# Two attention heads at a time in the row and column halves of TensorE, and the mLSTM gates in four column groups

**Profile.** How to read it: one execution, slowest core, us unless ns; L and a number is a source line. 1 busy time by engine, 2 the same in 40 slices (tenths; PEclk the granted TensorE clock), 3 DMA queues, 4 the chain that set the end, 5 groups by cost and what they waited for, 6 DMA issues and landing times.

```text
span 2790.7 us, 28425 instructions
## 1 busy us (share of the span) xinstructions
PE 2509.1 (90%) x10929; PEld 1896.7 (68%) x10929; DVE 1398.6 (50%) x2194; ACT 996.8 (36%) x1583; POOL 1100.5 (39%) x592
## 2 busy tenths in 40 slices
PE   5988868979999899887898898996999999999997
PEld 2767435747888677744575677784787667888886
DVE  4899954576556339994406543314211557203322
ACT  2224446243323333534534232324222445422233
POOL 1436532533444535642353343453433211444443
PEclk8999989979999999988998899998999999999998
DMA  6522100625566232210032243332222110243331
GB/s 204 182 87 83 57 15 1 217 70 181 183 196 194 91 107 83 79 64 1 16 121 91 91 141 125 118 99 83 61 61 78 27 30 10 91 128 99 91 106 46
DMA packets 157975, 265.70 MB, mean 95 GB/s; under 512 B 27793, under 2 KB 35473, under 8 KB 157841
## 3 DMA queue, kind: packets, MB, share of 16 engines
q1 hardware_dynamic: 149488, 249.53, 28.7%
q10 hardware_dynamic: 8352, 14.35, 1.5%
HBM read 255.46 MB, written 8.39 MB: 95 GB/s over the span
## 4 chain that ended last, share of the span: by engine, by line
PE 69%; DVE 20%; ACT 5%; issue 2%; DMA 2%; POOL 2%; SPq 0%; DVEq 0%; ACTq 0%
PE bank L627 20%; PE bank L628 19%; PE bank L629 19%; DVE bank L1830 7%; PE bank L923 2%; PE bank L736 2%; DVE acc L1860 2%; DVE gemv_acc L1680 1%; PE bank L903 1%; PE bank L911 1%; DMA w_raw<-in_w_ada 1%; DVE y L1747 1%; DVE den L1769 1%; PE bank L904 1%; DVE acc L1857 1%
## 5 line engine op out<-in xcount | busy, mean ns | idle before, releaser
L2212 POOL TENSOR_TENSOR w_lo<-w_raw,w_hi 128x1024 fp32r<-128x1024 f32 x344 | 820.1, 2406 | 1095.2 <-ACT w_hi L1081 1094.6
L627 PE MATMUL bank<-h_hi,w_lo 128*128 128x512 f32 x1728 | 703.1, 407 | 74.0 <-DVE h_lo L1722 22.2
L628 PE MATMUL bank<-h_lo,w_hi 128*128 128x512 f32 x1728 | 687.0, 398 | 0.0
L629 PE MATMUL bank<-h_hi,w_hi 128*128 128x512 f32 x1728 | 685.1, 396 | 0.0
L1081 ACT ACTIVATE w_hi<-w_raw 128x1024 fp32r<-128x1024 f32 x344 | 344.1, 1041 | 877.7 <-PE bank L629 661.1
L627 PEld LDWEIGHTS bank<-h_hi,w_lo 128*128 128x128 f32 x1728 | 332.1, 192 | 168.3 <-issue 83.2
L629 PEld LDWEIGHTS bank<-h_hi,w_hi 128*128 128x128 f32 x1728 | 333.0, 193 | 72.4
L628 PEld LDWEIGHTS bank<-h_lo,w_hi 128*128 128x128 f32 x1728 | 333.7, 193 | 68.1 <-issue 3.1
L1830 DVE SCALAR_TENSOR_TENSOR bank<-a_pad,params,bank 128x512 f32<-128x512 f32 x406 | 276.6, 749 | 2.1
L627 PE MATMUL bank<-f_hi,w_lo 128*128 128x512 f32 x512 | 203.0, 397 | 4.4 <-DVE f_lo L1948 1.9
L628 PE MATMUL bank<-f_lo,w_hi 128*128 128x512 f32 x512 | 201.6, 394 | 0.0
(11 more groups left out here) (295 smaller groups left out, 3651.9 us busy)
## 6 DMA issues: line engine op xcount, KB each, us to landing
w_raw<-in_w_in SPq DMA_DIRECT2D x144, 512.0 KB, 3.7
w_raw<-in_w_ff SPq DMA_DIRECT2D x128, 512.0 KB, 4.2
w_raw<-in_w_ada SPq DMA_DIRECT2D x96, 512.0 KB, 4.5
w_raw<-in_w_out SPq DMA_DIRECT2D x32, 512.0 KB, 3.9
w_raw<-in_w_mod SPq DMA_DIRECT2D x24, 512.0 KB, 5.5
x_spill<-x_all ACTq DMA_DIRECT2D x3, 2048.0 KB, 9.1
x_old<-x_spill ACTq DMA_DIRECT2D x2, 2048.0 KB, 11.0
w_raw<-in_w_out_attn SPq DMA_DIRECT2D x8, 512.0 KB, 3.6
```

Source lines behind the costliest of these rows:

```text
L627: pe.e.matmul(ps, w_lo[t][:, c0:c0 + P], hi, start=first, stop=False, skip_group_check=True)
L628: pe.e.matmul(ps, w_hi[t][:, c0:c0 + P], lo, start=False, stop=False, skip_group_check=True)
L629: return pe.e.matmul(ps, w_hi[t][:, c0:c0 + P], hi, start=False, stop=last, skip_group_check=True)
L2212: pool.e.tensor_tensor(w_lo[t][:, place], raw[s][:, 0:size], w_hi[t][:, place].bitcast(F32), ALU.subtract).then_inc(raw_free[s], 1)
```

**Starting point.**

| | us |
|---|---|
| median of 3 runs | 2792.39 (2790.54 to 2800.6) |
| the profiled execution, its own time | 2792.14 |
| its span in the trace | 2790.7 |
| TensorE busy | 2509.1 (90%) |
| VectorE busy | 1398.6 (50%) |
| GpSimd busy | 1100.5 (39%) |
| ScalarE busy | 996.8 (36%) |
| granted TensorE clock, mean | 0.941 of full speed |

**Computes.**

```python
# first block, in the mixer, for each of two layers: 8 gates per token
qkv = jnp.moveaxis(jnp.concatenate([q, k, v], -1).reshape(B, T, H, 3 * Dh), 2, 3).reshape(B, T, 3 * D_MLSTM)
gates = qkv @ w_gates + b_gates          # (512 x 3072) @ (3072 x 8)
ig, fg = gates[..., :H], gates[..., H:]  # H = 4
lf = jax.nn.log_sigmoid(fg)              # both go to the mLSTM recurrence

# second block: 16 heads of 64, 512 tokens as 8 rows x 64 columns, window 8 x 16, 256 context keys
s_nb  = einsum('bqhd,bpqjhd->bqhpj', q_r, k_win) * scale + bias
s_ctx = einsum('bqhd,bchd->bqhc', q_r, k_ctx) * scale
p = softmax(concatenate([s_nb, s_ctx], -1))
out = einsum('bqhpj,bpqjhd->bqhd', p_nb, v_win) + einsum('bqhc,bchd->bqhd', p_ctx, v_ctx)
y_b = (silu(z_b) * out) @ w_out_attn     # g_b, z_b: slices of h @ w_in
```

**Modification.** A unit of the attention is now a pair of heads and 16 grid columns, 32 units in all. Scores of the two heads stand beside each other in the program, one on rows 0 to 63 and one on rows 64 to 127 of the array, into two banks; values likewise on the two column halves of one bank. VectorE and ScalarE do the same instructions as before, two heads side by side, except that the copy of the result takes 128 partitions once per pair. The `g_b` product is made tile by tile (one bank held instead of four, both weight blocks needed from the start), 24 of its steps before the attention, 24 among its units and the last 16 behind it; before it was 24 and 40. The gates' matmuls write to four groups of 32 columns, one for each mLSTM head, so that sums over heads are made afterwards by a selecting matmul, one for the forget gates (as before) and one new one for the input gates.

```diff
+PAIR = (slice(0, A_DIM), slice(A_DIM, 2 * A_DIM))
 # gates
-  mm = pe.e.matmul(ps[0:8, :], wg[:, 2 * s + m, 8 * hd:8 * hd + 8], qkv[s, hd, m][:, :],
-                   start=(s, m, hd) == (0, 0, 0), stop=(s, m, hd) == (2, 1, HEADS - 1))
+  mm = pe.e.matmul(ps[32 * hd:32 * hd + 32, :], wg[:, 2 * s + m, :], qkv[s, hd, m][:, :],
+                   start=(s, m) == (0, 0), stop=(s, m) == (2, 1))
...
-  pe.e.matmul(ps[0:4, :], ident[0:8, 4:8], g8[:, :], start=True, stop=True).then_inc(
+  pe.e.matmul(ps[0:4, :], gate_sel[:, HEADS:], gates_sb[:, :], start=True, stop=True).then_inc(
       banks.close(("forget", l)), 1)
+  ps = banks.take(("input", l), (row_step, (l, "c")))
+  pe.e.matmul(ps[0:4, :], gate_sel[:, 0:HEADS], gates_sb[:, :], start=True, stop=True).then_inc(
+      banks.close(("input", l)), 1)
...
 # attention on TensorE
+def attention_scores(u):
+    e2, i = work[u]
+    ps = [banks.take(("scores2", u, t), (p_e, (u, t, 1))) for t in range(2)]
...
+    for t, part in enumerate(PAIR):
+        pe.e.matmul(ps[t][:, 0:NB], q2[e2][part, i * P:(i + 1) * P], kv[part], start=True, stop=True)
+    for t, part in enumerate(PAIR):
+        pe.e.matmul(ps[t][:, NB:], q2[e2][part, i * P:(i + 1) * P], kc[part, e2, :], start=True,
+                    stop=True).then_inc(banks.close(("scores2", u, t)), 1)
...
+def attention_values(u):
...
+    for k in range(4):
+        for t, part in enumerate(PAIR):
+            col = slice(P * e2 + A_DIM * t, P * e2 + A_DIM * t + A_DIM)
+            vk = vw[:, 2 * i + k, col] if k < 2 else vc[:, k - 2, col]
+            m = pe.e.matmul(ps[part, i * P:(i + 1) * P], vk, prt[2 * (u % 2) + t][:, k * P:(k + 1) * P],
+                            start=k == 0, stop=k == 3)
...
+def tile_steps(key, group, rhs, bank, drained):
+    feed.both(key, group)
+    blocks = [(key, group, kh) for kh in range(2)]
+    for blk in blocks:
+        block_ready(blk)
+    for m in range(4):
+        n = 4 * group + m
+        ps = banks.take(bank(n), drained(n))
+        for k in range(DT):
+            hi, lo, ready = rhs(k)
+            pe.wait_ge(*ready)
+            mm = three(ps[:, :], slot_of[blocks[k // 4]], 512 * (k % 4) + P * m, hi, lo, k == 0, k == DT - 1)
...
+            yield
+    feed.prefetch()
...
-    for n in range(len(work) + 3):
-        if n < len(work):
-            attention_scores(n)
-        if 0 <= n - 2 < len(work):
-            attention_turn(n - 2)
-        if 0 <= n - 3 < len(work):
-            attention_values(n - 3)
-        next(filler, None)
+    for u in range(len(work) + 3):
+        if u < len(work):
+            attention_scores(u)
+        if u % 4 < 3 and u < len(work):
+            next(filler)
+        if 0 <= u - 2 < len(work):
+            attention_turn(u - 2)
+        if 0 <= u - 3 < len(work):
+            attention_values(u - 3)
...
-work = [(hd, i) for hd in range(A_HEADS) for i in range(N_CH)]
+work = [(e2, i) for e2 in range(A_HEADS // 2) for i in range(N_CH)]
...
 # VectorE, the same instructions for t = 0 and t = 1 in turn
+def attention_max(u):
+    for step in range(3):
+        for t in range(2):
...
+            if step == 0:
+                dve.e.reduce_max(top, ps[:, NB:], AX.X).then_inc(top_step.mark(u, t, 0), 1)
+            elif step == 1:
...
+                dve.wait_ge(*bias_ready.at(hd, v))
...
+                dve.e.tensor_tensor_reduce(prob[:, 0:NB], ps[:, 0:NB], bias[t][:, v, :], 1.0, top, ALU.add,
+                                           ALU.max, neg).then_inc(top_step.mark(u, t, 1), 1)
+            else:
+                dve.e.tensor_scalar(neg, neg, -1.0, None, ALU.mult).then_inc(p_max.mark(u, t), 1)
```

More of the change, by code:

```diff
@@ L255, in build @@
         rowmax, rowsum, c_col = misc[:, 8:16], misc[:, 16:48], misc[:, 48:64]
-        gate_bias = [par2[0:8, 96 + l:97 + l] for l in range(DEPTH)]
+        gate_bias = [par2[:, 96 + l:97 + l] for l in range(DEPTH)]
+        gate_sel = at("gate_select", 103, [P, 2 * HEADS], part=456)
         width = [0]
@@ L300, in build @@
         x_old = at("x_old", 60, [P, DT, T])
-        g8 = at("gates", 75, [8, T])
+        gates_sb = at("gates", 75, [P, T])
         row_t, row_lf, row_ones = (at(n, s, [4, T]) for n, s in (("row_t", 96), ("row_lf", 97), ("row_ones", 98)))
@@ L336, in build @@
         toep = [at(f"toeplitz{i}", 55, [P, ROWS, TOEP], part=256 + ROWS * TOEP * i) for i in range(2)]
-        pr = [at(f"prob{i}", s, [P, T]) for i, s in enumerate((57, 58, 99))]
-        prt = [at(f"prob_t{i}", 100 + i, [P, T]) for i in range(3)]
+        pr = [at(f"prob{i}", s, [P, T]) for i, s in enumerate((57, 58, 99, 32, 30, 31))]
+        prt = [at(f"prob_t{i}", s, [P, T]) for i, s in enumerate((100, 101, 102, 33))]
         zo = [(at(f"zo_hi{i}", 67 + i, [P, T], F32R), at(f"zo_lo{i}", 75 + i, [P, T], F32R)) for i in range(DT)]
@@ L479, in need, with both @@
                     self.step()
+            def both(self, key, group):
+                for blk in ((key, group, 0), (key, group, 1)):
+                    while blk not in self.ready:
+                        self.step()
+                    self.ready.remove(blk)
             def prefetch(self):
@@ L839, in layer @@
                 pe.wait_ge(*gates_ready.at(l))
-                pe.e.matmul(ps[0:4, :], ident[0:8, 4:8], g8[:, :], start=True, stop=True).then_inc(
+                pe.wait_ge(*consts.at("gate_sel"))
+                pe.e.matmul(ps[0:4, :], gate_sel[:, HEADS:], gates_sb[:, :], start=True, stop=True).then_inc(
                     banks.close(("forget", l)), 1)
+                ps = banks.take(("input", l), (row_step, (l, "c")))
+                pe.e.matmul(ps[0:4, :], gate_sel[:, 0:HEADS], gates_sb[:, :], start=True, stop=True).then_inc(
+                    banks.close(("input", l)), 1)
                 head(l, 0, 1)
@@ L902, in attention_scores @@
                 pe.wait_ge(*kc_ready.at(e2 // 2))
[L903 to L909, removed]
-                for k in range(4):
-                    m = pe.e.transpose(ps[:, k * P:(k + 1) * P], pr[n % 3][:, k * P:(k + 1) * P], ident[:, :])
-                m.then_inc(banks.close(("turn", n)), 1)
@@ L914, in attention_values @@
[L914 to L924, removed]
+                kv = k2[e2][:, :].rearrange("p (r c) -> p r c", r=ROWS)[:, :, K_START[i]:K_START[i] + K_COLS]
@@ new lines, in attention_scores, with attention_turn @@
+                for t, part in enumerate(PAIR):
[3 more added lines that the diff above has]
+                                stop=True).then_inc(banks.close(("scores2", u, t)), 1)
+            def attention_turn(u):
+                for t in range(2):
+                    ps = banks.take(("turn", u, t), (p_turned, (u, t)))
+                    pe.wait_ge(*p_norm.at(u, t))
+                    for k in range(4):
+                        m = pe.e.transpose(ps[:, k * P:(k + 1) * P], pr[2 * (u % 3) + t][:, k * P:(k + 1) * P],
+                                           ident[:, :])
+                    m.then_inc(banks.close(("turn", u, t)), 1)
@@ new lines, in attention_values @@
+            def attention_values(u):
+                e2, i = work[u]
+                bank = ("attn", e2)
+                ps = banks.take(bank, (attn_out, (e2,))) if i == 0 else banks.of[bank]
+                for t in range(2):
+                    pe.wait_ge(*p_turned.at(u, t))
+                for k in range(4):
+                    for t, part in enumerate(PAIR):
[3 more added lines that the diff above has]
+                                        start=k == 0, stop=k == 3)
@@ L927, in attention_values @@
                 else:
-                    m.then_inc(attn_read.mark(n), 1)
+                    m.then_inc(attn_read.mark(u), 1)
+            def tile_steps(key, group, rhs, bank, drained):
[10 more added lines that the diff above has]
+                        mm = three(ps[:, :], slot_of[blocks[k // 4]], 512 * (k % 4) + P * m, hi, lo, k == 0, k == DT - 1)
+                        if m == 3 and k == 3:
+                            read_by[blocks[0]] = block_read, blocks[0]
+                            mm.then_inc(block_read.mark(*blocks[0]), 1)
+                        if k == DT - 1:
+                            read_by[blocks[1]] = full, bank(n)
+                            mm.then_inc(banks.close(bank(n)), 1)
+                        yield
+                feed.prefetch()
             def second():
@@ L1005, in g_b @@
                     for g in range(2):
-                        yield from gemm_steps("g_b", g, DT, h, lambda n: ("g_b", n), lambda n: (gb_copied, (n,)))
+                        yield from tile_steps("g_b", g, h, lambda n: ("g_b", n), lambda n: (gb_copied, (n,)))
                 filler = g_b()
@@ L1321, in layer @@
                 act.wait_ge(*params_ready.at(2))
-                act.e.activation(g8[:, :], banks.of["gates", l][0:8, :], ACT.Identity, bias=gate_bias[l]).then_inc(
```

(167 more changed lines are left out.)

**Estimate beforehand.** TensorE was taken to set the attention's pace, busy 212 of 218 us. Overlap takes 53 us away, 14 for the chain and 4 for g_b blocks come back, gates zero: net 35 us, 2757 us, range 2736 to 2781.

**Effect.** Change in run time: -1.1%.

The change took 2763.53 us (median; 2758.89 to 2767.03), the kernel before it 2793.06 us on the same chip. The ratio is 0.9889, with a 95% interval from 0.9862 to 0.9916: 1.1% faster, 29.5 us by the medians.

A forecast was written before the change was run, and what follows sets the result against it.

The forecast's parts named there:

- halves that do not overlap: Attention: strongest way to end slower; TensorE keeps its 212 us, g_b steps and block waits add, about 2803 us; slower 0.05.
- The overlap: Attention on TensorE: two heads' scores and values overlap 1.65 instead of 2, 2.5 us a pair, taking 53 us away.
- The give-back in the chain: Attention: with TensorE near 165 us and VectorE 128, the chain from scores to turn begins to show, 14 us given back.
- The blocks of `g_b`: Weight blocks of the g_b product: both must be split before a group starts, some 4 us given back.
- The gates at zero: Gates: 10 us or more shorter a layer, but TensorE already waits 6.5 us behind them for VectorE's taps; worth zero.

**Why the prediction was right, and where its terms were off.**

**The direction and the main cause.** The forecast was 2757 us, 35 us faster, since TensorE set the pace of the attention and two heads would share its rows and columns. The kernel became 29.5 us faster, and the overlap in TensorE is the main cause: with the same pairs and the same instructions on every engine, but no two halves next to each other in TensorE's program, the attention took 209.5 us instead of 146.3 and the kernel 2823.34 us, a ratio of 1.0127 to the kernel before it where the change has 0.9889. The prediction named halves that do not overlap as the way to end slower and priced it at 11 us; it cost 1.3%, some 35 us, above all because the waits for weight blocks told below are in it.

**The overlap was under-sized.** The prediction took 53 us from TensorE, because it let a head start only beside the second record of the other (1.65 heads at a time). Measured: a pair's scores and values take 2.09 us, what one head's took, two at a time. 4.16 - 2.09 us over 32 pairs is 66 us. The traces show no such stagger: the records of the two halves start 0.01 us apart, the first ones too.

**The give-back in the chain.** The prediction gave back 14 us, since VectorE's 128 us would come close to TensorE's 165 in the chain from scores to probabilities. Neither number came out. The 165 is not the prediction's own sum (212 less 53 is 159, and the 16 `g_b` steps that leave the attention take 11 more); TensorE was busy for 122 us. VectorE was busy for 107: with two heads side by side the same instructions were shorter, and with the heads in turn it was 128.8. TensorE waits 24.4 of 146.3 us in the attention where it waited 6.0 of 218.2, 18 us more, but by what ended the waits only some 7 of these 18 are the chain's (8.5 us for VectorE's copies of results and 3.3 for probabilities, against some 4.6 before); the other 11 belong to `g_b` (6.7 us for ScalarE's copies of its tiles and 5.7 for a weight block, against 1.4). VectorE did come close: taking the heads of a pair in turn on VectorE alone made the attention 20 us longer, with the halves running together, 6 of them waits and 14 a lower granted clock (0.89 instead of 0.97); without the overlap the same order made it 10 us shorter. The Trainium skill's page "TensorEngine Tiling (Array Packing)", section "PSUM Bottleneck", states that tiling speeds up TensorE but not the copying out of PSUM, which may become the bottleneck; the trace agrees in part: TensorE's waits for VectorE's copies of results out of PSUM went from 0.3 to 8.5 us, but that did not become the limit of the stage.

**The blocks of `g_b` were the term most off.** Predicted 4 us; measured 25.5 outside the attention, besides the 5.7 us wait for a block inside it. Ahead of the attention 16.1 us are lost: the second weight block, now needed at the start, stood behind six biases that wait for memory, and TensorE rested for 19.1 us. With only that order changed on GpSimd the wait was 4.6 us (3.84 in the kernel before the change) and the ratio 0.9848 instead of 0.9889, 11 us. Behind the attention another 9.4 us are lost (20.4 less the 11.0 of the 16 moved steps): 6.45 are a wait for the blocks of `z_b`, that cannot be split before the last tile of `g_b` has been read, and the 2.9 left are work behind it that took 46.5 us at a granted clock of 0.94 and 43.6 us at full clock before. That half was not tried apart. The prediction counted the splits and not what stands ahead of them in GpSimd's program.

**The gates at zero** was near. The prediction held that shorter gates only lengthen TensorE's wait for VectorE's convolution taps. They became four times as fast, 5.3 us instead of 20.7 a layer, and in layer 0 the wait went from 6.49 to 21.04 us; with the gates put back the kernel's ratio was 0.9890, the same. The prediction missed that the bank for the added selecting matmul can shift the rotation of banks: in layer 1 TensorE waits 23.28 us for a bank of the taps at an earlier place, and VectorE's gate rows start 5.2 us later behind the taps. From the last tap of layer 1 to the first transpose of v in the second block the trace is 3.5 us longer; with gates and bank put back together those 3.5 us came back. The bank alone was not tried.

**The sum.** Predicted: -53 + 14 + 4 + 0 = -35. By the two traces: the attention -71.9, of which 11.0 are steps moved behind it, so -60.9; the blocks +25.5; up to the transposes of v +4.0; the rest -0.4: -31.8. The attention's -71.9 are 90.2 us less work of TensorE and 18.3 us more waiting. Of the work, 66 us are the overlap; some 14 are the 16 moved steps, which took 0.89 us each between units and 0.69 behind; some 6 are the transposes of two heads standing together; some 4 were not followed. Against the forecast the attention gave 22 us more than its -53 + 14, and the blocks cost 21 us more than their 4. That the total came out within 6 us is luck to that extent.

**What to carry to other kernels.**

Two products with half the rows or columns were worth pairing here, where TensorE was busy for 212 of the stage's 218 us: the second head's scores and values cost no time of their own, 2.09 us for two heads where one took 2.08. Then look at once at the next engine of the chain, and at the seams: a product that needs its weights earlier than before needs everything ahead of those weights, on every engine's program, to have moved too. Shortening work in front of a wait for another engine brought nothing here, 15 us a layer in the gates, and one more buffer taken may move that wait to a worse place.

**What the runs showed of the hardware that was not expected.**

- Four column groups ran four at a time: 24 float32 matmuls of 512 columns in 5.3 us instead of 20.7, a factor of 3.9. The Trainium skill's page "TensorE: Matmul & The Clock Gate", section "Measured speedup vs the span model", has 2.38 for three column tiles, which is 79% of a threefold gain; the four groups here reached 98% of a fourfold one. No run here has three.
- With the program's order one head after the other, the pair's scores still took 1.07 us: TensorE ran the second head's score matmul beside the first head's, ahead of another matmul of the first head. Records of the other half that stand four records further on in the program were started beside the first ones. At eight records' distance (the values) the first four ran alone, and the pair took 1.51 us instead of 1.02. With a transpose over the full array between the heads, each head took its 2.66 us again.
- After resting 19.1 us, TensorE's first three `g_b` steps took 1.42, 1.28 and 1.25 us instead of 0.69, about twice as long, which is the lower of the clock's two levels; the granted clock of the window was 0.74. That is about 1.9 us on top of the wait. After a rest of 4.6 us, with the biases moved, it was the same: 1.42, 1.28 and 1.28 us.
